# Expert weights: a raw piece's buffer is given back at TensorE's first product of the first row half in that piece, not at its last

### What is the reference?

```python
def hier_moe(x, w_grp, b_grp, w_er, b_er, w_gate, w_up, w_down):
    ...   # top-1 group, then top-2 experts inside it; combine holds the gates
    out = jnp.zeros_like(xt)
    for e in range(N_EXPERTS):
        y = (jax.nn.silu(xt @ w_gate[e]) * (xt @ w_up[e])) @ w_down[e]
        out = out + combine[:, e:e + 1] * y
    return out.reshape(b_, s, dm)
```

### What was edited?

A new count, `s_free`, goes up at the first of the 12 products of the first row half (it reuses a semaphore of an earlier stage, which stands at 1, hence the offset `FREE = 1`). SyncE's reloads wait for it instead of for `s_wused`. The split buffers still go by `s_wused`. Cut to its core:

```diff
+        s_free, FREE = s_rdiag, 1
...
-            sp.wait_ge(s_wused, 1 + SPLITS)
+            sp.wait_ge(s_free, FREE + 1)
             load_piece(0, sp.value_load(tab[0:1, 1:2], min_val=0, max_val=NE - 1))
...
                     for d in range(1, 7):
                         later, j = TURN[d]
-                        sp.wait_ge(s_wused, 6 * u + d + 1 + SPLITS)
+                        sp.wait_ge(s_free, 6 * u + d + 1 + FREE)
                         load_piece(j, e2 if later else e1)
...
             for d in (1, 2, 3, 5, 6):
-                sp.wait_ge(s_wused, 6 * n_loop + d + 1 + SPLITS)
+                sp.wait_ge(s_free, 6 * n_loop + d + 1 + FREE)
                 load_piece(TURN[d][1], e1)
...
-            def split3(bank, ah, al, bh, bl, start, stop):
-
-                mm(bank, ah, bh, start=start, stop=False)
+            def split3(bank, ah, al, bh, bl, start, stop, frees=False):
+
+                first = mm(bank, ah, bh, start=start, stop=False)
+                if frees:
+                    first.then_inc(s_free, 1)
...
-                    gate_up(par, j, j, 0).then_inc(s_wused, 1)
+                    gate_up(par, j, j, 0, frees=True).then_inc(s_wused, 1)
...
-                down(4, 2, 0, 0)
+                down(4, 2, 0, 0, frees=True)
                 down(4, 2, 0, 1).then_inc(s_wused, 1)
...
-            gate_up(0, 0, 0, 0).then_inc(s_wused, 1)
+            gate_up(0, 0, 0, 0, frees=True).then_inc(s_wused, 1)
```

More of the change, by code:

```diff
@@ L2248, in next_x_group, with gate_up @@
                 x_half(g, par, 0).then_inc(s_xt, 1)
-            def gate_up(par, j, slot, hf, chunks=range(4)):
+            def gate_up(par, j, slot, hf, chunks=range(4), frees=False):
                 for k in chunks:
@@ L2254, in gate_up @@
                                   XL[:, par, kk, P * hf:P * hf + P], WH[:, slot, F * k:F * k + F],
-                                  WLS[slot][:, F * k:F * k + F], kk == 0, kk == KD - 1)
+                                  WLS[slot][:, F * k:F * k + F], kk == 0, kk == KD - 1, frees and k == 0)
                 return last
@@ L2276, in down_bank, with down @@
                 return PS[:, 1 + 2 * half if hf else 4 + half, :]
-            def down(j, slot, hf, half, first=True):
+            def down(j, slot, hf, half, first=True, frees=False):
                 bank = down_bank(hf, half)
@@ L2283, in down @@
                     last = split3(bank, HH[:, f, P * hf:P * hf + P], HL[:, f, P * hf:P * hf + P],
-                                  WH[:, slot, w], WLS[slot][:, w], first and f == 0, f == 3)
+                                  WH[:, slot, w], WLS[slot][:, w], first and f == 0, f == 3, frees and k == 0)
                 return last
@@ L2335, in unit @@
                 next_x_group(2, 1 - par, next_second)
-                gate_up(par, 3, 0, 0).then_inc(s_wused, 1)
+                gate_up(par, 3, 0, 0, frees=True).then_inc(s_wused, 1)
                 pe.wait_ge(s_xl, 4 * u + 6)
@@ L2342, in unit @@
                 second_gate_up(1 - par, 0, 1, next_second)
-                gate_up(1 - par, 0, 1, 0, range(2))
+                gate_up(1 - par, 0, 1, 0, range(2), frees=True)
                 with pe.If(second > 0):
@@ L2362, in unit @@
                     nc.tensor.sem_inc(s_dn1, 1)
-                down(5, 0, 0, 0)
+                down(5, 0, 0, 0, frees=True)
                 down(5, 0, 0, 1).then_inc(s_wused, 1)
```

### What did one profiled run look like?

The page is one execution under the profiler, slowest core; times in us unless marked ns, Lnnn a source line. Parts: engine busy times, 40 slices in busy tenths (PEclk is TensorE's granted clock), DMA queues, the critical chain, the costliest instruction groups (busy, mean ns, idle before and its releaser), DMA issues.

```text
span 936.8 us, 16632 instructions
## 1 busy us (share of the span) xinstructions
PE 888.7 (95%) x5168; PEld 717.6 (77%) x5169; DVE 666.5 (71%) x1166; ACT 448.1 (48%) x710; POOL 295.5 (32%) x307
## 2 busy tenths in 40 slices
PE   8999999999999989999978999999999999999974
PEld 7888788888888868888866777877887676676652
DVE  7882357576575888777687887668646888888774
ACT  7422425353343533222233667556545666676662
POOL 0300000000000001000105688475436685786463
PEclk9999999999999999999978899999999999999997
DMA  8531103011200763212646899979885999999876
GB/s 304 139 106 45 45 23 113 24 57 57 62 30 22 218 234 113 90 69 77 238 180 208 293 378 375 326 214 322 244 253 195 335 328 334 329 313 375 257 250 262
DMA packets 86201, 183.59 MB, mean 196 GB/s; under 512 B 8395, under 2 KB 29216, under 8 KB 86146
## 3 DMA queue, kind: packets, MB, share of 16 engines
q1 hardware_dynamic: 76114, 153.48, 47.2%
q0 software_dynamic: 9872, 29.32, 11.9%
q10 hardware_dynamic: 160, 0.07, 0.0%
HBM read 150.89 MB, written 31.40 MB: 195 GB/s over the span
## 4 chain that ended last, share of the span: by engine, by line
PE 75%; DVE 7%; issue 7%; DMA 3%; ACT 3%; POOL 2%; POOLq 1%; DVEq 0%; SPq 0%; ACTq 0%
PE PS L1946 20%; PE PS L1948 18%; PE PS L1947 18%; PE PS L2241 2%; PE PS L2268 2%; DMA RAW<-in_w_up_dram 1%; PE PS L2154 1%; DMA XG<-acc_dram,idxc 1%; DMA XT<-in_x_dram 1%; DVE WP L595 1%; PE PS L2079 1%; PE PS L2296 1%; PE PS L2209 1%; PE PS L2053 1%; PE PS L1953 1%
## 5 line engine op out<-in xcount | busy, mean ns | idle before, releaser
L1669 DVE TENSOR_TENSOR WL<-RAW,WH 128x2048 fp32r<-128x2048 f32 x94 | 214.2, 2289 | 54.7 <-ACT WH L1071 54.1
L1071 ACT ACTIVATE WH<-RAW 128x2048 fp32r<-128x2048 f32 x96 | 183.7, 1914 | 37.3 <-PE PS L1948 15.1
L1946 PE MATMUL PS<-WH,XH 128*128 128x512 f32 x304 | 127.5, 419 | 2.4 <-issue 1.5
L1948 PE MATMUL PS<-WH,XL 128*128 128x512 f32 x304 | 119.9, 395 | 0.0
L1947 PE MATMUL PS<-WL,XH 128*128 128x512 f32 x304 | 119.6, 393 | 0.0
L810 POOL TENSOR_TENSOR dst<-dst,stat 128x4 f32<-128x4 f32 x8 | 8.2, 1020 | 328.5 <-DVE dst L1626 328.5
L818 POOL TENSOR_TENSOR stat<-stat 128x1 f32<-128x1 f32 x107 | 74.9, 709 | 54.7 <-ACT YB L1180 28.1
L1946 PE MATMUL PS<-HNH,WP 128*128 128x512 f32 x208 | 84.9, 408 | 1.6 <-issue 1.6
L1947 PE MATMUL PS<-HNL,WP 128*128 128x512 f32 x208 | 82.6, 397 | 0.0
L1948 PE MATMUL PS<-HNH,WP 128*128 128x512 f32 x208 | 82.4, 396 | 0.0
L1946 PEld LDWEIGHTS PS<-WH,XH 128*128 128x128 f32 x304 | 57.6, 190 | 23.2 <-issue 13.3
(11 more groups left out here) (383 smaller groups left out, 1936.2 us busy)
## 6 DMA issues: line engine op xcount, KB each, us to landing
RAW<-in_w_gate_dram SPq DMA_DIRECT2D x32, 1024.0 KB
RAW<-in_w_up_dram SPq DMA_DIRECT2D x32, 1024.0 KB
RAW<-in_w_down_dram SPq DMA_DIRECT2D x32, 1024.0 KB
wraw<-in_w_in_dram SPq DMA_DIRECT2D x22, 512.0 KB, 4.2
XT<-in_x_dram SPq DMA_DIRECT2D x8, 512.0 KB, 7.2
vo_dram<-vo SPq DMA_DIRECT2D x16, 256.0 KB, 2.1
wout<-in_w_out_dram SPq DMA_DIRECT2D x4, 1024.0 KB, 6.9
VM<-vo_dram SPq DMA_DIRECT2D x16, 256.0 KB, 5.5
```

The source lines that it names most:

```text
L1071: A(WH[:, d % SPLITS, :], RAW[:, j, :], ACT.Copy).then_inc(s_whi, 1)
L1669: V.tensor_tensor(WLS[d % SPLITS][:, :], RAW[:, TURN[d][1] if d else 0, :], WH[:, d % SPLITS, :].bitcast(fp32), ALU.subtract).then_inc(s_w ...
L1946: mm(bank, ah, bh, start=start, stop=False)
L1948: return mm(bank, al, bh, start=False, stop=stop)
```

### How fast was the old version?

| | |
|---|---|
| median of 3 runs | 939.72 us |
| the profiled execution's own time | 939.8 us |
| its span in the profile | 936.8 us |
| mean granted TensorE clock | 0.979 |
| TensorE matmuls busy | 888.7 us (95%) |
| VectorE busy | 666.5 us (71%) |
| ScalarE busy | 448.1 us (48%) |
| GpSimd busy | 295.5 us (32%) |
| queue q1 (weights and other plain transfers) | 153.48 MB, 47.2% of 16 engines |
| queue q0 (gathers and scatters) | 29.32 MB, 11.9% |

### Faster or slower?

Run time stayed within half a per cent, down by 0.48%.

The changed kernel takes 933.31 us (median of 6 runs, 931.31 to 935.04) against 939.22 us for the kernel before (median of 6 runs by then, 933.68 to 941.09). The ratio is 0.9952, with a 95% interval of 0.9933 to 0.9971: 4.5 us faster, between 2.7 and 6.3 us. Timed twice more, on two chips and each time against fresh runs of the kernel before, it gave 0.9943 (0.9925 to 0.9961) and 0.9945 (0.9928 to 0.9962). The profiled execution took 935.04 us, with a span of 933.2 us.

What follows compares the result with a forecast made beforehand. It took TensorE to bound the kernel (busy 400.70 of 420 us) and summed -2.5 - 0.7 - 0.3 to about -3.5 us, predicting 936.3 us, range 931 to 942.5.

Steps and rivals of the forecast that it cites:

- A reload starts about 2.5 us sooner: All reloads of raw pieces: each issued about eleven products earlier, so it starts about 2.5 us sooner.
- the largest wait is at the stage's start: Piece issued at 503.33, split at 510.75 after 3.98 us of waiting; earlier issue gives nearly its whole 2.5 us.
- the clock there adds to it: Stage's start, granted clock 0.77: an earlier issue should also give some tenths by the clock, -0.7 us in the sum.
- transfer engines 0.76 busy: Stage's start: transfer engines are 0.76 busy during the largest wait, so an earlier issue should give nearly its whole 2.5 us.
- The size of that place: Stage's start: -2.5 us for the earlier issue and -0.7 us for the clock.
- The later waits: ScalarE's waits after the stage's start: cheaper, 0.5 to 1 us for all together, entered in the sum as -0.3 us.
- The reason given for that small term: Later waits, 765 to 780 us: transfer engines are full (1.05), so starting sooner only lengthens the queue.
- The late piece between 765 and 780 us: ScalarE waits long there, but TensorE is busy all 15.00 us; the slack of the split buffers swallows the wait.
- The way to the other side: Last third: weight loads ahead of gathers and scatters add some 4 us TensorE idle; about 942 us; slower by over 1%: 0.07.
- the first term: Stage's start: the largest wait, -2.5 us for the earlier issue and -0.7 us for the clock.
- the second: All later waits together: -0.3 us in the sum, after an estimate of 0.5 to 1 us.

### Why was the prediction right, and which of its terms was not?

The main cause: weight pieces landed late at a few places, held up the in-order queues of ScalarE and VectorE, and through them TensorE. Issued 2.5 us sooner, they come in time: ScalarE's waits for raw pieces between 500 and 905 us fell from 14.5 to 2.5 us in the pair of profiles, and the kernel became 4.5 us faster (ratio 0.9952; 0.9943 and 0.9945 when timed again). The dearest single place is the first unit, the first 256 rows or fewer of the expert stage. With the very first reload alone issued early, the kernel gained 1.3 us in one timing (0.9986, 0.9966 to 1.0007, not clear of noise) and 2.3 us in another (0.9975, 0.9959 to 0.9990), in which the whole change gained 5.2 us. With that same reload held back by one more piece, the kernel before lost 2.2 us.

- "A reload starts about 2.5 us sooner": right. The first is issued 1.27 instead of 3.78 us after the stage's first product, 2.51 us sooner, and its data is split 3.1 us sooner.
- That the largest wait is at the stage's start, and that the clock there adds to it: right, and shown by the runs. TensorE stood idle for 3.81 us in the first unit before, and in the kernel after it paused three times for under 1 us; the granted clock from 515 to 520 us went from 0.50 to 1.00. With all reloads early but the first, both the pause (4.18 us) and the half clock were back.
- The reason given for that, transfer engines 0.76 busy, was read from the wrong window. 0.76 is their share from 510 to 525 us, and the wait ended at 510.75; in the two windows from 505 to 510 us, in which ScalarE waited, it was 0.97 and 0.99. The room was ahead of the wait: from 502.5 to 505 us their share was 0.20, and 0.95 with the change. The forecast for this place held all the same, which is in part luck.
- The size of that place, -2.5 us for the idle time and -0.7 us for the clock: the split was off. From the transposes behind the pause to the end of the unit took 11.7 us before, at half clock at first, and 10.0 us with the pause filled by 16 dummy products that compute nothing, which kept the clock at 1.00; it was also 10.0 us with only the first reload early. So the clock cost some 1.7 us of the unit. The pause itself shrank so that the transposes began 3.1 us sooner. Of these 4.8 us the unit ended 3.5 us sooner in the kernel after, as other waits came up in it (see the gates below), and 4.4 us sooner with only the first reload early. At the end of the kernel that reload alone was worth 1.3 and 2.3 us, less than the 3.2 us of the sum.
- One trace prices this wait poorly. With this reload issued as late as before, ScalarE waited 3.98 us in the profile before, 4.32 us with all other reloads early, and 1.97 and 2.09 us in two kernels that filled the pause with dummy products and had TensorE's first two units written out ahead of its loop. The kernel with 16 dummies, the last of these, was 1.6 us faster (0.4 to 2.8), and how much of that is the clock and how much the earlier piece stays open.
- The later waits, entered in the sum at -0.3 us (the sentence before it had estimated 0.5 to 1 us): by the medians this term was the most mis-sized. All reloads early but the first gave 1.5 us by themselves (0.9966 to 1.0003), and on top of the first one, in the same rounds, the other 89 gave 2.8 us (5.2 less 2.3, by ratios 0.9945 and 0.9975). The 25 reloads of the first four units gave 3.8 us. The intervals are wide, so the size is not fixed, only that it is likely well above 0.3 us.
- The reason given for that small term, that on full transfer engines an earlier start only lengthens the queue, did not hold for the waits. Between 755 and 770 us the engines were full in both kernels (1.03 and more), and yet the wait of 3.60 us for a gate piece there was gone in the kernel after. With all reloads early but the first, the waits after 530 us fell from 10.5 to 2.9 us. The engines are also full in stretches only, not throughout: their share is 0.77 from 500 to 522 us and 0.79 from 600 to 720 us. That a head start won there is carried into the full stretch behind it fits these numbers, but no run shows it by itself. In the kernel before, three stretches:

```profile
500.00:522.00 22.00, 18.16 (x75) 13.94 (x74) 15.41 (x21) 10.37 (x12) 11.60 (x13) 0.84 0.77 263
522.00:600.00 78.00, 76.13 (x350) 60.34 (x349) 63.68 (x47) 53.63 (x45) 59.41 (x58) 1.00 1.01 356
600.00:720.00 120.00, 119.92 (x632) 94.38 (x631) 74.97 (x73) 62.46 (x65) 57.83 (x56) 1.00 0.79 250
```

and after, where the engines move 316 instead of 263 GB/s in the first of them:

```profile
500.00:522.00 22.00, 19.82 (x89) 14.81 (x89) 18.69 (x23) 12.36 (x13) 15.59 (x12) 1.00 0.91 316
522.00:600.00 78.00, 75.85 (x352) 60.46 (x352) 61.90 (x49) 53.23 (x47) 57.68 (x60) 1.00 1.02 362
```

- The prediction added its terms as if they were independent. That they are not is suggested and not shown. A stall may give the transfers time to run ahead: with only the first reload early, ScalarE's waits for pieces after 530 us were 13.2 and 14.7 us in two traces, against 10.5 us before. But they were 11.6 to 12.4 us in three other kernels without an early reload, one of them with a longer stall. By the times, whether the later reloads are worth more once the stall is gone (2.8 against 1.5 us) stays open too, as the intervals allow both to be equal.
- The late piece between 765 and 780 us, which by the prediction TensorE doesn't feel: right. ScalarE waited 3.60 us for it, until 766.65 us, but TensorE had no idle time behind it, and its last product of that unit began 3.5 us earlier in the kernel after than in the kernel before, no more than in the unit ahead. Where the later waits cost TensorE time, if they did, it was at other places; the runs don't name them.
- The way to the other side, loads in front of the gathers: it exists, but small. In the kernel after, VectorE waits 1.63 us in the first unit for the gathered gates, a wait that the kernel before doesn't have, and the first unit ends 25.0 us after its first product; with only the first reload early it ends at 24.0 and 24.1 us and there is no such wait. In two more traces of the changed kernel that wait was 1.60 and 0.67 us, and the unit ended at 25.2 and 24.6 us. About 0.5 to 1 us was lost that way. In the last third, where the prediction placed this loss, TensorE's idle time from 850 to 900 us went from 3.65 to 4.61 us, 1.0 us and not 4.

```profile
514.94 0.75 DVE L1773 SCALAR_TENSOR_TENSOR HB<-HB,gt,PS 128x512 f32<-128x512 f32 x1 [1.63 <-DMA gt<-comb_dram,gix]
```

The forecast was a gain of 3.4 us, and the three measurements gave 4.5, 5.3 and 5.2 us. That it came so near is partly luck: by the medians the first term was too large by about 1 us, the second too small by about 2.5 us, and the two errors cancel in part.

### What carries over to other kernels?

Look for the consumer that stands in an in-order queue behind a late transfer: the engine that pays need not be waiting for that data, and the wait to look for is the helpers', here ScalarE's and VectorE's. A buffer that is only read by an early part of a step should be given back there, and the worth of it is judged by what the transfer engines do when the reload is issued (a share of 0.20 in the gap ahead of the first reload here), not only when the data is wanted. Don't take it for granted that the gains of single stalls add up: take one away and look at the next ones.

### What did the runs show of the hardware?

- A TensorE pause of 3.8 us cost more than itself: products of 512 columns then started every 0.43 instead of 0.23 us until about 521.8 us, some 5 us after it took up work again, which cost some 1.7 us. With the first 25 reloads early a pause of 2.11 us was followed by a clock of 0.50 from 515 to 517.5 us. In the kernel after, three pauses of 0.53 to 0.85 us in the same place left it at 1.00.
- A dummy product of 128 columns in float32 appears as two instructions; 16 of them took 3.74 us and 32 took 7.31 us, 0.23 us each at full clock.
- A kernel with 16 dummy products in the first unit, and TensorE's first two units written out ahead of its loop, was 0.17% faster than the kernel before (0.9983, 0.9970 to 0.9996).
- The same reload, issued 3.8 us after the stage's first product, was waited for between 1.97 and 4.32 us in four executions, each of another kernel.
- VectorE waited 1.63, 1.60 and 0.67 us for the same gather in three executions of the changed kernel.
